# A decoder step on eight cores: other queues and gates for the first loads, and another order for the pooling groups of the first tile

## The diff under test

Block 0's x and the vector of gains and taps are issued on two queues (that of the sync engine and that of ScalarE) and not on one. Block 1's x waits for the first weight unit, where it waited for the last quarter of block 0's x, and its second half comes in two DMAs. The units from the fifth on wait for the second half of block 2's x, where they waited for the first. In block 1 the four pooling groups run side by side; the squares of block 2 are issued ahead of them, all on ScalarE, the statistics follow slices 3 and 4, and the norm is closed ahead of the groups' evictions. In the other blocks, groups 0 and 1 are evicted ahead of groups 2 and 3; in block 0 the squares of block 1 come behind that eviction, and slices 5 and 7 of them go to VectorE (before: 6 and 7).

```diff
-        def x_in(b, sem, k0=0, k1=8, after=()):
-            P.dma("sp", "semX%d" % sem, (lambda e: e.dma_start(
+        def x_in(b, sem, k0=0, k1=8, after=(), eng="sp"):
+            P.dma(eng, "semX%d" % sem, (lambda e: e.dma_start(
...
-        for q in range(4):
-            x_in(0, q, 2 * q, 2 * q + 2)
-        P.dma("sp", "semC", lambda e: e.dma_start(out=VEC[:, :], in_=vec_d), w=["VEC"])
+        for q, eng in enumerate(("sp", "act", "sp", "act")):
+            x_in(0, q, 2 * q, 2 * q + 2, eng=eng)
+        P.dma("act", "semC", lambda e: e.dma_start(out=VEC[:, :], in_=vec_d), w=["VEC"])
...
-        x_in(1, 4, 0, 4, after=[rkey(0, 6)])
-        x_in(1, 5, 4, 8)
+        x_in(1, 4, 0, 4, after=[("w", 0)])
+        x_in(1, 5, 4, 6)
+        x_in(1, 8, 6, 8)
...
-        gate_first[4] = [rkey(2, 0)]
+        gate_first[4] = [rkey(2, 4)]
...
-        def u_block(b, uu, bk, breaks=None):
-            for h in (0, 2):
-                outs = [(bk[g], (b,), wlhs(uu[g], 8)) for g in (h, h + 1)]
-                mm_kouter(outs, lambda b_, k: Hb(b_, k, 16), lambda b_, k: hrk(b_, k, 16), 8,
-                          [wkey(uu[h]), wkey(uu[h + 1])], halo=16, breaks=breaks if h else None)
+        def u_groups(b, uu, bk, gs, breaks=None):
+            mm_kouter([(bk[g], (b,), wlhs(uu[g], 8)) for g in gs], lambda b_, k: Hb(b_, k, 16),
+                      lambda b_, k: hrk(b_, k, 16), 8, [wkey(uu[g]) for g in gs], halo=16, breaks=breaks)
...
+                nm = None
                 if t == 0 and b < 2:
-                    nm = Norm(b + 1, sq_H(b + 1), alt=(6, 7))
-                    brk = {1: [lambda k=k: nm.square(k) for k in range(8)], 3: [lambda: nm.mm(4)],
-                           7: [lambda: nm.mm(4)]}
+                    nm = Norm(b + 1, sq_H(b + 1), alt=((5, 7), ())[b])
+                if b == 1:
+
+                    for k in range(8):
+                        nm.square(k)
+                    bk = [banks(1) for _ in range(4)]
+                    u_groups(b, uu, bk, range(4), {3: [lambda: nm.mm(4)], 4: [lambda: nm.mm(4)]})
+                    nm.finish()
+                    u_evac(b, pos, bk, rws)
                 else:
-                    brk = None
-                bk = [banks(1) for _ in range(4)]
-                u_block(b, uu, bk, brk)
-                u_evac(b, pos, bk, rws, (0,))
-                if brk:
-                    nm.finish()
-                u_evac(b, pos, bk, rws, (1, 2, 3))
-                if brk:
+                    bk = [banks(1) for _ in range(2)]
+                    u_groups(b, uu, bk, (0, 1))
+                    u_evac(b, pos, bk, rws, (0, 1))
+                    if nm:
+                        for k in range(8):
+                            nm.square(k)
+                    bk += [banks(1) for _ in range(2)]
+                    u_groups(b, uu, bk, (2, 3), {3: [lambda: nm.mm(4)], 7: [lambda: nm.mm(4)]} if nm else None)
+                    if nm:
+                        nm.finish()
+                    u_evac(b, pos, bk, rws, (2, 3))
+                if nm:
                     run(applies(apply_h, nm, GM, range(8)))
```

More of the change, by code:

```diff
@@ L913, in build_program @@
                 if t == 0 and pi == 0:
-                    hk = {0: [state_bases], 1: [lambda: x_in(3, 8)]}
+                    hk = {0: [state_bases], 1: [lambda: x_in(3, 11)]}
                 if t == 0 and pi == 1:
```

## What the kernel has to compute

```python
def layer(r, p, pool_prev, ...):
    h = rmsnorm(r, g_mix)
    proj = h @ w_in                       # columns: u (512) | B | C | h
    u = proj[..., :POOL_WIDTH]            # 4 pooling groups of 128 channels
    y_pool, pool_new = pool_mix(u, pool_prev, pos, w_pool, pool_scale)
    ...                                   # gated conv, output projection, ConvFFN, embedding
```

## The kernel as it stood

| what | value |
|---|---|
| median of three executions | 841.95 us (841.61 to 842.26) |
| profiled execution: time, span of its slowest core | 842.14 us, 840.5 us |
| busy share of the span: TensorE, VectorE, ScalarE, GpSimd | 96%, 67%, 42%, 28% |
| chain that ended last: TensorE, VectorE, DMA | 90%, 3%, 2% |
| last quarter of block 0's x read by the squares | 10.41 us |
| first matmul of the pooling groups of blocks 0, 1, 2 | 14.63, 28.58, 40.49 us |

### Its profile

The page is one execution under the profiler, slowest core; times in us unless marked ns, Lnnn a source line. Parts: engine busy times, 40 slices in busy tenths (PEclk is TensorE's granted clock), DMA queues, the critical chain, the costliest instruction groups (busy, mean ns, idle before and its releaser), DMA issues.

```text
span 840.5 us, 13290 instructions; the slowest of 8 cores (838.1 to 840.5 us)
## 1 busy us (share of the span) xinstructions
PE 802.8 (96%) x4180; PEld 785.3 (93%) x4180; DVE 565.9 (67%) x850; ACT 350.5 (42%) x573; POOL 232.3 (28%) x329
## 2 busy tenths in 40 slices
PE   4799999999999999999999999989999999999993
PEld 3699999999999999999999999989999999999992
DVE  3468747777655774577664867775786876676576
ACT  2523334555303552455446545214552152355463
POOL 2111102154412342244402011211255154244200
PEclk9999999999999999999999999999999999999997
DMA  9844362455482426254446138791466947555625
GB/s 263 250 116 135 82 157 70 132 151 125 126 225 73 110 76 182 82 133 106 120 132 185 57 97 229 203 285 54 149 208 197 334 151 191 186 168 183 172 70 187
DMA packets 36019, 129.33 MB, mean 154 GB/s; under 512 B 4208, under 2 KB 6896, under 8 KB 35184
## 3 DMA queue, kind: packets, MB, share of 16 engines
q0 software_dynamic: 30880, 107.26, 45.7%
q1 hardware_dynamic: 5072, 21.22, 8.2%
HBM read 119.44 MB, written 9.88 MB: 154 GB/s over the span
## 4 chain that ended last, share of the span: by engine, by line
PE 90%; DVE 3%; DMA 2%; ACT 2%; issue 1%; POOL 0%; DVEq 0%; ACTq 0%; POOLq 0%
PE PS L317 90%; DMA WS<-wst 2%; DVE SCR L175 1%; DVE R L175 1%; DVE H L175 1%; ACT RS L169 1%; DVE SCR L172 0%; DMA R<-xT 0%; ACT SCR L169 0%; ACT L169 0%; POOL WS L284 0%; ACT GB L169 0%; DVE GB L175 0%; DVEq L1021 0%; DVEq L1025 0%
## 5 line engine op out<-in xcount | busy, mean ns | idle before, releaser
L317 PE MATMUL PS<-H,WS 128*128 128x418 f32 (+5 forms) x2720 | 532.0, 354 | 10.7 <-DVE H L175 8.7
L317 PEld LDWEIGHTS PS<-H,WS 128*128 128x128 f32 x2720 | 511.7, 189 | 21.6 <-issue 14.5
L175 DVE SCALAR_TENSOR_TENSOR SCR<-PS,VEC,SCR 128x832 f32<-128x832 f32 (+3 forms) x288 | 247.4, 873 | 73.7 <-ACT SCR L169 55.8
L317 PE MATMUL PS<-GB,WS 128*128 128x416 f32 (+1 forms) x1280 | 255.7, 351 | 5.2 <-DVE R L172 2.3
L317 PEld LDWEIGHTS PS<-GB,WS 128*128 128x128 f32 x1280 | 239.3, 189 | 8.9 <-issue 7.3
L284 POOL DMA_DIRECT2D WS<-wst x204 | 111.7, 550 | 275.7 <-PE PS L317 256.4
L169 ACT ACTIVATE SCR<-PS,VEC 128x832 f32<-128x832 f32 (+3 forms) x144 | 125.4, 876 | 115.5 <-PE PS L317 115.2
L172 POOL TENSOR_TENSOR GB<-SCR 128x832 fp32r<-128x832 f32 (+3 forms) x72 | 112.3, 1560 | 205.5 <-DVE SCR L175 192.6
L172 DVE TENSOR_TENSOR R<-PS,R 128x416 f32<-128x416 f32 (+3 forms) x128 | 84.5, 691 | 67.3 <-PE PS L317 66.9
L175 DVE SCALAR_TENSOR_TENSOR H<-R,VEC,RS 128x416 fp32r<-128x416 f32 (+1 forms) x112 | 67.3, 643 | 49.4 <-ACT RS L169 49.4
L169 ACT ACTIVATE H<-R 128x416 fp32r<-128x416 f32 (+1 forms) x96 | 50.0, 548 | 75.0 <-DVE R L172 61.5
(11 more groups left out here) (49 smaller groups left out, 193.4 us busy)
## 6 DMA issues: line engine op xcount, KB each, us to landing
WS<-wst POOLq DMA_DIRECT2D x188, 512.0 KB, 5.9
yT<-R SPq DMA_DIRECT2D x4, 1664.0 KB, 9.4
WS<-wst POOLq DMA_DIRECT2D x16, 384.0 KB, 3.9
R<-xT SPq DMA_DIRECT2D x4, 832.0 KB, 13.2
R<-xT SPq DMA_DIRECT2D x2, 1664.0 KB, 10.4
GB<-pT POOLq DMA_DIRECT2D x5, 416.0 KB, 4.7
R<-xT SPq DMA_DIRECT2D x4, 416.0 KB, 6.2
SCR<-xT SPq DMA_DIRECT2D x1, 1664.0 KB, 13.7
```

The lines of the kernel that those rows point to most:

```text
L175: P.op("dve", (lambda e: e.scalar_tensor_tensor(out=out, in0=in0, scalar=scalar, in1=in1, op0=op0, op1=op1)), r=r, w=w)
L317: ins = e.matmul(o, l, m, start=st, stop=sp)
```

## On the chip

New time over old: 0.9973, so close to no change.

The changed kernel takes 840.04 us (median), the kernel before 842.10 us beside it: a ratio of 0.9973, 95% interval 0.9965 to 0.9981. That is 2.1 us less, where 4.6 us were forecast. (Single executions disturbed on one die, up to 887 us, are left out of the ratio.)

What follows compares the result with a forecast made beforehand. The change acts on the first 46 us of 842 us; TensorE is busy nearly without a break afterwards, so gains should reach the end almost whole. Start 2.0 us plus block 1 2.6 us: 4.6 us, giving 837.4 us, range 834.8 to 840.6 us.

Steps and rivals of the forecast that it cites:

- block 0's x over two queues: Start of block 0: issuing its x on two queues should start the first half about 1 us earlier.
- a gain of 2.6 us: Block 1: side-by-side groups limited by TensorE, next norm closed beneath the last steps; 9.3 against 11.9 us.
- 3.3 us of gain: Block 1 before the clock term: 8.2 us of matmuls and perhaps 0.4 us of norm closing, against 11.9 us.
- 0.7 us for the clock: Block 1: granted clock of 0.77, hidden before behind VectorE's pace, would show and cost 0.7 us.
- Block 0's wait for weights: Block 0: holding block 1's x behind the first weight unit should remove a 1.7 us wait for weights.
- 0.7 us of new wait for the statistics: Second half of block 0: block 1's squares stand behind two ScalarE evictions, so statistics wait about 0.7 us.
- 2.0 us from the start: Start: net gain from the removed weight wait and earlier first half, less the statistics' wait.
- The forecast's turn to the slower side: Block 1's later x and block 2's ScalarE squares delay statistics 3 us per block, TensorE's clock falls: 844 us; slower 0.06.

## Looking back

### Why the prediction was half right

**The main cause of the outcome.** The kernel got faster, 842.10 to 840.04 us, by block 1's side-by-side groups with block 2's norm closed beneath them: put alone into the kernel before, they gave 839.40 us, a ratio of 0.9968, against 0.9973 for the whole change. The rest of the change yields nothing that can be seen in sum. Its two queues, alone in the kernel before, cost 4.0 us (846.28 against 842.31 us). In the changed kernel, where block 1's x waits behind the first weight unit, the cost is smaller and not settled: with one queue again it took 838.85 us, 1.2 us less, and the intervals overlap. The new gate for block 1's x is worth 2.9 us there (with the old gate: 842.91 us).

**The step that failed** was that block 0's x over two queues "should start the first half about 1 us earlier". The groups of block 0 start 0.87 us later in the mean of the cores (14.77 to 15.64 us), and 16.96 us on the slowest. The whole of x came hardly sooner: the last half was read by the squares at 10.26 us (mean), the last quarter at 10.55 us before. But the first quarter, once alone in front, now arrives together with the second, at 6.92 and not at 4.95 us. The first weight unit waits for that quarter and is issued at 7.45 and not at 5.49 us. The forecast went by when x is complete and not by what hangs on its first piece. With one queue again in the changed kernel, block 0's groups started at 14.73 us in the mean, as before. That a late issue of the weights alone does the harm, without any second queue, was shown in the kernel before with one queue and only the weights' gate moved to the second quarter: first weight issue at 7.62 us, and 847.69 us against 841.89 us. A smaller part of the 0.87 us is the norm itself: block 0's first norm write began at 14.27 us in the mean and at 13.86 us before, which is 4.0 us behind the squares of the last half of x, where it was 3.3 us behind those of the last quarter; two squares in a row now stand ahead of it.

The Trainium skill, page "DMA: Bandwidth & Descriptors", section "Issuing engines are not separate DMA queues", says that DMAs started by different engines run on the same 16 DMA engines and interleave, and that issuing from several saves only the time of issuing. This trace agrees: 10.55 and 10.26 us for the last of x. Its section "Queues, rings and completion order" says that each DMA engine takes turns between queues packet by packet. The joint arrival of the first two quarters, two squares back to back at 7.80 us on the slowest core, fits that.

**Block 1, right in the mechanism, and in the size partly by luck.** Forecast was a gain of 2.6 us, from TensorE as the limit and the norm closed beneath the last steps. From block 1's first matmul to block 2's first norm write the kernel before took 11.04 us and the changed one 8.36 us (means): 2.68 us. Another 0.44 us came in block 2, which took 9.06 and then 8.62 us from that write to its last eviction. But two misses cancel in the 2.68 us. The forecast had 3.3 us of gain less 0.7 us for the clock. On the two cores at a granted clock of 1.00 block 1's first 16 matmuls took 3.36 us and the stretch 7.17 us, a gain of 3.9 us; on the other six they took 4.9 us and it 8.75 us. So the clock cost 1.6 us where it fell, 1.2 us in the mean.

**Block 0's wait for weights: removed, but its size and its price were off.** Forecast were 1.7 us of wait gone and 0.7 us of new wait for the statistics, 1.0 us in all. The 24 matmuls that had a wait in their middle now take 6.42 to 7.34 us without one. The 1.7 us were read on one core, the slowest; over the eight cores of before the timelines show 0 to 2.2 us, 0.9 us in the mean. Core 4 of before:

```profile
21.38 1.80 PE L317 MATMUL PS<-H,WS 128*128 128x432 f32 x8 [1.69 <-DMA WS<-wst]
...
23.02 0.92 PE L317 MATMUL PS<-H,ONES 128*128 128x416 f32 x4
...
23.78 1.73 PE L317 MATMUL PS<-H,WS 128*128 128x432 f32 x8
```

The squares of block 1, behind two evictions, hold the statistics: from the end of the 24 matmuls to the next eight it is 1.64 us on the slowest core (23.77 to 25.41 us) and was 0.60 us (23.18 to 23.78 us), so 1.0 us where 0.7 was taken. From block 0's first matmul to block 1's it is 13.32 us in the mean, 13.54 us before: only 0.2 us of the 1.0 us is left.

**The sum.** Forecast: 2.0 us from the start and 2.6 us from block 1. Measured, in means: 0.65 us lost at the start (28.31 to 28.96 us), 3.12 us won behind it, so 2.47 us at block 2's last eviction; 1.6 us on the latest core (49.18 to 47.57 us). The run ends 2.06 us earlier. So the start missed its forecast by 2.65 us: 1.87 us of it is block 0's first half (1 us sooner forecast, 0.87 us later measured), 0.8 us the wait and its price. The forecast's turn to the slower side, with block 1's x held too late by its gate, did not come: with the old gate the changed kernel was slower, at 842.91 us.

**What stays open.** With x of block 0 on one queue the changed kernel took 838.85 us, ratio 0.9960 (0.9946 to 0.9974). This interval and that of the whole change overlap, so the difference of 1.2 us isn't settled; nothing shows that the two queues alone account for the forecast's excess. In its profile the last eviction of block 2 comes 1.5 us sooner in the mean and 2.8 us sooner on the latest core, and 1.2 us of the mean is TensorE's clock in block 1. Its start stays 0.3 us behind that of before (28.62 to 28.31 us), so the start gains nothing even then: the new wait for the statistics takes what the removed wait gives. The later gate of the fifth unit, the new order of evictions, and the new gate of block 1's x in the kernel before were not run by themselves. Why 0.4 us of the mean lead at block 2's last eviction (2.47 us) is missing in the mean of the spans (839.2 to 837.1 us) was not followed.

### What to carry to other kernels

Before a transfer is split over queues, look at what waits for its first piece: here two queues brought the whole hardly sooner (10.26 against 10.55 us) and the first piece 2 us later, and weights issued 2.1 us later, with nothing else changed, cost 5.8 us. Take the size of a wait from all cores: 1.7 us on the slowest was 0.9 us in the mean. When a load is released late, see which loads queue with it; order them by when they are needed, as the gate behind the first weight unit did. Where an engine is paced by another's writes, give it more work per write and close the next block's norm beneath it: that was worth 2.7 us of the 11 us between two blocks.

### What the runs showed of the hardware

TensorE's clock parted the cores of one run. In the side-by-side block the first 16 matmuls took 3.36 us on cores 0 and 4 of the changed kernel (granted clock 1.00 in that stretch, the 2.4 GHz level) and 4.9 us on the other six. On core 3 the stretch reads

```profile
30.20:35.10 4.90, 4.88 (x17) 4.57 (x18) 3.81 (x7) 3.40 (x8) 3.70 (x7) 0.65 0.44 140
```

with the clock at 0.65, a mean of its two levels, 1.2 and 2.4 GHz. Ahead of it TensorE had been idle for 2.3 us in both kinds of cores. With block 0's x on one queue all eight cores took 3.3 to 3.4 us; core 3 in that kernel, in the window from 28.50 to 36.00 us:

```profile
28.50:36.00 7.50, 6.99 (x36) 6.82 (x37) 4.31 (x8) 5.06 (x11) 3.31 (x7) 1.00 0.84 217
```

With side by side alone, the four cores whose clock fell in block 1 end at 837.1 to 837.8 us and the other four at 834.8 to 835.9 us, so the fall is still there at the end of the run. What decides whether it falls was not found.
